# Sample attention with the softmax weights stationary in four column groups and the value pages moving

### What is the reference?

```python
DEC_BATCH, DEC_SEQ, PAST_LEN, PAGE_SIZE = 8, 4, 256, 128
DIFF_HEADS, DIFF_DQK, DIFF_DV = 4, 64, 128

def block(qb, qp):
    s = jnp.einsum('bqhd,bkhd->bhqk', qb, k).astype(jnp.float32) * scale
    s = jnp.where(k_pos[None, :] <= qp[:, None], s, -jnp.inf)
    a = jax.nn.softmax(s, axis=-1).reshape(B, H, 2, qb.shape[1], Lk)
    w = a[:, :, 0] - lam * a[:, :, 1]
    return jnp.einsum('bhqk,bkhv->bqhv', w, v32)
...
# in each of the 2 layers, for the samples:
past_k = cache_k[l][page_table].reshape(bs, past_len, 2 * DIFF_HEADS, DIFF_DQK)
past_v = cache_v[l][page_table].reshape(bs, past_len, DIFF_HEADS, DIFF_DV)
k_all = jnp.concatenate([past_k, k_d], axis=1)
v_all = jnp.concatenate([past_v, v_d], axis=1)
attn = _diff_attention(q_d, k_all, v_all, pos, k_pos, lam)
```

### Which lines change?

In the value stage the operands trade places. The weights of one sequence and head are now stationary: 16 columns (4 sequences by 4 tokens), of which only the own sequence's 4 are not zero, so that all sequences of a group add up in one accumulator. Head `hd` writes partitions 32·hd to 32·hd+15, that is its own column group, and the 128 value columns of the page move. `d_wTz` holds these blocks for a page; two memsets at each layer's first group make the zeros, behind the wait for the group's scores and for the stores that used the same memory. The output has tokens on the partitions, so that it is copied to SBUF (`d_o`), turned once per group by TensorE, and copied to `oraw`. The small matmul that signalled the end of the stage becomes a wait of TensorE for its own last page and a semaphore increment.

```diff
--- before.py
+++ after.py
@@ -248,9 +248,11 @@
         t = a_T.again()
         d_qbd = t.put("d_qbd", [P, DEC_BATCH, HEADS, 2, DEC_SEQ * HEADS])
         d_es = t.put("d_es", [P, 2 * PAGE + NS])
-        d_wTs, d_wTn = t.put("d_wTs", [P, PAGES, 4, HEADS, DEC_SEQ]), t.put("d_wTn", [NS, 4, HEADS, DEC_SEQ])
+        d_wTn, d_o = t.put("d_wTn", [NS, HEADS, NS]), t.put("d_o", [P, DV])
         d_nm, d_l, d_rc = t.put("d_nm", [P, 2]), t.put("d_l", [P, 2]), t.put("d_rc", [P, 2])
-        d_V = a_VM.again().put("d_V", [P, 4, HEADS * DV])
+        WB = 4 * HEADS * 4 * DEC_SEQ
+        t = a_VM.again()
+        d_V, d_wTz = t.put("d_V", [P, 4, HEADS * DV]), t.put("d_wTz", [P, PAGES * WB + 4 * DEC_SEQ])
         t = a_MG.again()
         d_kr = t.put("d_kr", [P, 4, HEADS, P])
         d_KT = t.put("d_KT", [P, HEADS, PAGES * PAGE])
@@ -368,7 +370,7 @@
 
 
         s.qbd_ready, s.ss_ps, s.ss_nm, s.ss_e, s.ss_w = signals("qbd_ready ss_ps ss_nm ss_e ss_w")
-        s.st_ps, s.st_red, s.sp_ps, s.sp_copied = signals("st_ps st_red sp_ps sp_copied")
+        s.st_ps, s.st_red, s.sp_ps, s.sp_sb, s.sp_tok, s.sp_copied = signals("st_ps st_red sp_ps sp_sb sp_tok sp_copied")
 
 
         s.u_lin, s.u_sig, s.first_done, s.u_mul = signals("u_lin u_sig first_done u_mul")
@@ -1575,6 +1577,9 @@
                         if g == 0:
                             dve.wait_ge(s.e_ready, 2 * PT * HEADS)
                             dve.wait_ge(s.w_ready, PT * HEADS)
+                            dve.wait_ge(s.kstore, 16 * 5)
+                            step(dve.memset(d_wTz[:, :], 0.0))
+                            step(dve.memset(d_wTn[:, :, :], 0.0))
                         dve.tensor_reduce(d_nm[:, 0:1], M[:, 0, 0:2 * PAGE + NS], AX.X, ALU.max, negate=True).then_inc(s.ss_nm, 1)
                         dve.wait_ge(s.ss_e, g + 1)
                         step(dve.reciprocal(d_rc[:, 0:1], d_l[:, 0:1]))
@@ -1583,14 +1588,19 @@
                         dve.wait_ge(s.st_ps, g + 1)
 
                         for pg in range(PAGES):
-                            v = M[:, 1, pg * P:(pg + 1) * P].rearrange("p (j h c t) -> p (j h) t c", j=4, h=HEADS, c=2)
-                            step(dve.tensor_reduce(d_wTs[:, pg, :, :, :].rearrange("p j h t -> p (j h) t"), v, AX.X, ALU.add))
-                        v = M[0:NS, 1, 2 * P:3 * P].rearrange("p (j h c t) -> p (j h) t c", j=4, h=HEADS, c=2)
-                        dve.tensor_reduce(d_wTn[:, :, :, :].rearrange("p j h t -> p (j h) t"), v, AX.X, ALU.add).then_inc(s.st_red, 1)
+                            v = M[:, 1, pg * P:(pg + 1) * P].rearrange("p (j h c t) -> p j h t c", j=4, h=HEADS, c=2)
+                            own = d_wTz[:, pg * WB:(pg + 1) * WB + 4 * DEC_SEQ].rearrange("p (j z) -> p j z", j=4)
+                            own = own[:, :, 0:WB // 4].rearrange("p j (h q) -> p j h q", h=HEADS)[:, :, :, 0:DEC_SEQ]
+                            step(dve.tensor_reduce(own, v, AX.X, ALU.add))
+                        v = M[0:NS, 1, 2 * P:3 * P].rearrange("p (j h c t) -> p j h t c", j=4, h=HEADS, c=2)
+                        own = d_wTn[:, :, 0:4 * DEC_SEQ].rearrange("p h (j t) -> p j h t", j=4)
+                        dve.tensor_reduce(own, v, AX.X, ALU.add).then_inc(s.st_red, 1)
                         outputs(2)
                         dve.wait_ge(s.sp_ps, g + 1)
+                        dve.tensor_copy(d_o[:, :], M[:, 0, 2 * PAGE + NS:2 * PAGE + NS + DV]).then_inc(s.sp_sb, 1)
+                        dve.wait_ge(s.sp_tok, g + 1)
                         dve.tensor_copy(oraw[2][:, :, SEQ + 16 * g:SEQ + 16 * (g + 1)],
-                                        M[:, 0, 2 * PAGE + NS:2 * PAGE + NS + 64].rearrange("p (h t) -> p h t", h=HEADS)
+                                        M[:, 1, 3 * P:4 * P].rearrange("p (h t) -> p h t", h=HEADS)[:, :, 0:4 * DEC_SEQ]
                                         ).then_inc(s.sp_copied, 1)
                     outputs(2 * 16 - outputs.n)
                     outputs()
@@ -1705,8 +1715,8 @@
                         pe.wait_ge(s.st_red, g + 1)
                         base = 2 * PAGE + NS
                         for hd in range(HEADS):
-                            pe.matmul(M[:, 0, base + 16 * hd:base + 16 * (hd + 1)], dv[0:NS, PT, hd, :], d_wTn[:, :, hd, :],
-                                      start=(hd == 0), stop=False, skip_group_check=True)
+                            pe.matmul(M[32 * hd:32 * (hd + 1), 0, base:base + DV], d_wTn[:, hd, :], dv[0:NS, PT, hd, :],
+                                      start=True, stop=False, skip_group_check=True)
                         for j in range(4):
                             for pg in range(PAGES):
                                 n = PAGES * (4 * g + j) + pg
@@ -1714,12 +1724,16 @@
                                 if pg:
                                     fill(1)
                                 for hd in range(HEADS):
-                                    c0 = base + 16 * hd + DEC_SEQ * j
-                                    mm = pe.matmul(M[:, 0, c0:c0 + DEC_SEQ], d_V[:, n % 4, hd * DV:(hd + 1) * DV],
-                                                   d_wTs[:, pg, j, hd, :], start=False, stop=(j == 3 and pg == 1),
+                                    c0 = pg * WB + (HEADS * j + hd) * 4 * DEC_SEQ
+                                    mm = pe.matmul(M[32 * hd:32 * hd + 4 * DEC_SEQ, 0, base:base + DV], d_wTz[:, c0:c0 + 4 * DEC_SEQ],
+                                                   d_V[:, n % 4, hd * DV:(hd + 1) * DV], start=False, stop=(j == 3 and pg == 1),
                                                    skip_group_check=True)
                                 mm.then_inc(s.v_used, 1)
-                        pe.matmul(M[0:1, 1, 500:502], ones[:, 0:1], ones[:, 0:2], start=True, stop=True).then_inc(s.sp_ps, 1)
+                        pe.wait_ge(s.v_used, PAGES * 4 * (g + 1))
+                        pe.sem_inc(s.sp_ps, 1)
+                        fill(1)
+                        pe.wait_ge(s.sp_sb, g + 1)
+                        pe.transpose(M[:, 1, 3 * P:4 * P], d_o[:, :], ident[:, :]).then_inc(s.sp_tok, 1)
                     fill(2 * 48 - fill.n)
                     branch_pe(pe, 2, fill)
 
```

### What does the profiler show before the change?

One profiled execution on the slowest core, in us unless ns is written; L12 is line 12 of the kernel. 1 busy time (PEld: TensorE's weight loads), 2 busy tenths in 40 slices (PEclk: granted clock), 3 DMA queues, 4 the chain that ended last, 5 costly groups with the idle time before them and its releaser, 6 DMA issues. The chain is left out here.

```text
span 2554.7 us, 43509 instructions
## 1 busy us (share of the span) xinstructions
PE 2359.1 (92%) x17974; PEld 2263.6 (89%) x17974; DVE 1067.4 (42%) x1289; ACT 690.3 (27%) x1006; POOL 1051.9 (41%) x472
## 2 busy tenths in 40 slices
PE   4989898989999999999969998978999999999996
PEld 3978797878899999999968988977898999999995
DVE  3173653641335443312534537356224444342236
ACT  3130313322214222222232131233222332222222
POOL 3444344432454444344344443434336444444431
PEclk9999899998999999999989999989899999999998
DMA  3522315223332332223135141331332323232221
GB/s 99 143 58 61 75 50 107 63 76 91 92 116 85 91 88 84 77 87 100 34 95 130 51 97 40 53 113 55 100 113 70 114 87 90 83 88 77 89 85 43
DMA packets 370870, 213.87 MB, mean 84 GB/s; under 512 B 34290, under 2 KB 356950, under 8 KB 370210
## 3 DMA queue, kind: packets, MB, share of 16 engines
q1 hardware_dynamic: 369186, 205.11, 29.3%
q10 hardware_dynamic: 1536, 6.69, 0.7%
HBM read 195.88 MB, written 15.88 MB: 83 GB/s over the span
## 5 line engine op out<-in xcount | busy, mean ns | idle before, releaser
L536 PE MATMUL G<-xH,wH 128*128 128x272 f32 x3616 | 789.6, 300 | 76.0 <-DVE xL L596 43.0
L536 PE MATMUL G<-xH,wL 128*128 128x272 f32 x3616 | 761.9, 293 | 0.0
L536 PE MATMUL G<-xL,wH 128*128 128x272 f32 x3616 | 760.9, 293 | 0.0
L536 PEld LDWEIGHTS G<-xH,wH 128*128 128x128 f32 x3616 | 581.2, 193 | 106.7 <-issue 54.2
L528 POOL TENSOR_TENSOR wL<-raw,wH 128x1024 fp32r<-128x1024 f32 (+2 forms) x186 | 421.3, 2265 | 599.1 <-ACT wH L1851 290.4
L536 PEld LDWEIGHTS G<-xL,wH 128*128 128x128 f32 x3616 | 583.3, 193 | 0.0
L536 PEld LDWEIGHTS G<-xH,wL 128*128 128x128 f32 x3616 | 579.4, 194 | 0.0
L481 POOL TENSOR_TENSOR wH<-raw,ones 128x1024 fp32r<-128x1024 f32 x120 | 234.3, 1953 | 698.0 <-PE G L536 691.9
L484 POOL TENSOR_TENSOR wL<-raw,wH 128x1024 fp32r<-128x1024 f32 x120 | 301.7, 2514 | 9.4
L465 ACT ACTIVATE wH<-raw 128x1024 fp32r<-128x1024 f32 (+2 forms) x116 | 105.5, 911 | 375.6 <-PE G L536 344.4
L1851 ACT ACTIVATE wH<-raw 128x1024 fp32r<-128x1024 f32 x82 | 87.0, 1061 | 325.8 <-PE G L536 325.8
(11 more groups left out here) (345 smaller groups left out, 3043.3 us busy)
## 6 DMA issues: line engine op xcount, KB each, us to landing
raw<-in_w_in SPq DMA_DIRECT2D x72, 512.0 KB, 3.8
raw<-in_w_gate SPq DMA_DIRECT2D x48, 512.0 KB, 3.8
raw<-in_w_ffn_gate SPq DMA_DIRECT2D x44, 512.0 KB, 3.8
raw<-in_w_ffn_up SPq DMA_DIRECT2D x44, 512.0 KB, 3.8
raw<-in_w_branch SPq DMA_DIRECT2D x24, 512.0 KB, 3.5
raw<-in_w_ffn_down SPq DMA_DIRECT2D x32, 384.0 KB, 3.3
raw<-in_w_ffn_down SPq DMA_DIRECT2D x32, 320.0 KB, 3.1
d_kr<-in_cache_k SPq DMA_DIRECT2D x32, 256.0 KB, 2.9
```

The source lines that it names most:

```text
L536: mm = pe.matmul(G[:, slot, half, 0:HALF], w[n % SPLIT][:, wk, :], x[:, xk, half * HALF:(half + 1) * HALF], start=(start and at == 0 and w ...
```

### How long did it take before?

| | |
|---|---|
| median of 3 runs | 2559.25 us (2553.18 to 2563.7) |
| profiled execution | 2556.49 us, span 2554.7 us |
| PE (matmul) busy | 2359.1 us, 92% |
| PEld (weight load) busy | 2263.6 us, 89% |
| DVE / ACT / POOL busy | 1067.4 / 690.3 / 1051.9 us |
| granted TensorE clock, mean | 0.955 of full |

### What was predicted before the run?

TensorE was taken to bound the changed stage, losing clock there rather than idling. From 2559 us, 19 off for clock, 6 off for cheaper passes and 3 added for costs gave 2537 us, range 2522 to 2557.

### Faster or slower?

New time over old: 0.9925, so faster.

| | before | after |
|---|---|---|
| median | 2559.25 us (2553.18 to 2563.7) | 2539.27 us (2534.52 to 2543.63) |
| profiled execution, span | 2554.7 us | 2537.5 us |
| PE busy | 2359.1 us | 2325.1 us |
| PEld busy | 2263.6 us | 2220.2 us |
| mean granted clock | 0.955 | 0.961 |

Five runs of each give a ratio of 0.9925, 95% interval 0.9903 to 0.9946: faster by 0.75%. The span is 17.2 us shorter, but TensorE's busy time fell by 34.0 us: about half of what it no longer does came back as idle time. Of that, 3.7 us are a wait elsewhere, for `B` (L690): 15.7 us here, 12.0 before, and between 6.8 and 15.7 in the profiles of the other runs, so it tells nothing of the change.

What follows compares the result with a forecast made beforehand.

Steps and rivals of the forecast that it cites:

- The clock, forecast at 18.6 us: First group's value stage in each layer: clock stays up with 128 columns moving, 23.7 to 14.4 us, 9.3 per layer.
- The price of a pass, forecast at 0.09 us: Value stage: a 128-column pass costs 0.11 us, 0.09 with column-group overlap; 72 passes in four groups save some 6 us.
- a value between no overlap and pairs: Value passes: no row showed column groups overlapping, so 0.09 us was taken, against 0.11 without overlap.
- The costs, forecast at 3 us: Added work: memsets and waits 0.7 us per layer; turn, copies and last-page wait 0.4 per group; together 3 us.
- The memsets ahead of the softmax: Between scores and softmax, where TensorE waits: first memset about 0.5 us, with the second and its waits 0.7 per layer.
- fill pieces hide most of the rest: End of each group: turn, copies and last-page wait add an estimated 0.4 us; fill pieces hide most of the rest.
- the other products keep their price: TensorE's products other than the value passes: price unchanged and their total fixed, so no term in the sum.
- the sum of 2537 us: Whole kernel: 2559 - 19 - 6 + 3 = 2537 us; faster by over 0.5% given 0.67.

### Why was the prediction right in the time, and where its terms were wrong?

The main cause of the measured 20 us is TensorE's clock in the value stage, which alone is worth as much. Beside it stand two terms that nearly cancel: the overlap of column groups, some 20 us less 5.5 for new waits, and some 13 us that are lost again behind the stage.

**The clock, forecast at 18.6 us: right.** The prediction said that the first group of each layer lost its clock where the passes streamed only 4 to 16 columns through each fresh 128-column load, and that with 128 streamed columns it would stay up. After the change the granted clock is 1.00 in that stage, which fell from 23.7 to 10.8 us. The kernel before with nothing changed but 128 columns streamed instead of 4 through the same loads (its sample output is then not the reference's) took 2535.96 us, 0.9921 of before (0.9905 to 0.9938). Its first group's stage was at 1.00 and lasted 14.3 us, 9.4 less. So the clock alone is worth as much as the whole change, and streaming 32 times as many columns cost nothing, since sixteen passes took 1.70 us either way. The idle time of 1.11 us ahead of that stage was still there, so it does not by itself bring the clock down. Four streamed columns do not by themselves either: the second group, with the same passes, kept 1.00 in the kernel before. Why is not settled; the idle time ahead of it was 0.27 us, and nothing was run on that.

**The price of a pass, forecast at 0.09 us, worth 6 us: mis-sized.** The prediction took a value between no overlap and pairs. Measured are 0.56 us for sixteen passes, 0.035 each, against 1.85 us, 0.12 each, for the same passes with all heads in one strip of 32 columns. Over 72 passes in each of four groups the passes give (0.106 - 0.035) x 288 = 20 us, from the 1.70 and 0.56 us for sixteen. Some 5.5 us of this goes to waits for value pages, new in the list of PE's waits (5.0 us of them ahead of the fill products). With all heads in one strip the kernel took 2554.6 us, 0.9989 of before, though its clock was at 1.00: without the overlap, the turn and what follows from it eat the clock's gain.

The Trainium skill, page "TensorEngine Tiling (Array Packing)", section "Performance Considerations", advises for a moving operand of 32 columns to swap the operands and use four column tiles; its table under "Overview" puts that at up to 4 times. This case, which moved 4 columns, stays within that: sixteen swapped passes take 1.92 us in one strip and 0.63 us in four, each with the end of its last pass, 3 times.

**The costs, forecast at 3 us: too high ahead of the stage, missed behind it.** The memsets ahead of the softmax were to cost 0.7 us in each layer; TensorE's wait there grew from 1.11 to 1.19 us only. The memsets took 0.50 and 0.17 us, but a multiplication of a single column on VectorE in the same chain took 0.16 us, where the first group of each layer had shown 1.00 before. That the two offset each other was not foreseen.

The step that failed is the one on the turn, "fill pieces hide most of the rest", and with it "the other products keep their price". Fill pieces do hide the turn, but their total is fixed, and the same pieces had been hiding something else. The turn at the end of each group takes one fill piece of 1.5 us ahead of the finished output, which so comes 2.3 us after the last pass. The finished output also releases the DMA queue for the third merge's weights, and from that signal to split weights takes 11 to 12 us. TensorE's remaining products last 9 us, where they lasted 12. So it waits 3.25 us in the first layer and 3.96 in the second, and then runs about 6 us at the 1.2 GHz level. In the first layer a lead of 15.4 us at the end of the second stage became one of 10.4 at the third merge. The shorter stage is not what makes this wait: with all heads in one strip, where the second group's stage was longer than before (15.4 against 14.3 us), it was there too, at 3.22 us.

With that one wait of the queue moved to the end of the scores, the changed kernel took 2529.2 us, 0.9889 of before, and in the first layer the stretch behind the stage was 6.3 us shorter, in the second 6.5, 13 us in all. In the kernel before the same move was worth nothing (0.9993, 0.9979 to 1.0007). The terms as measured, 18.6 and 20 less 5.5 and 13, come to some 20 us, as the whole does. So the clock was forecast for the right reason, but that the sum of 2537 us came out so near the measured 2539.27 is in part luck, because an overlap that was taken too small and a loss that was not foreseen cancelled.

### What carries over to other kernels?

A small moving operand can cost twice, in its own passes and in the clock of the products around it. Here the first group of each layer lost the clock and the second, with the same passes, did not, so look at the granted clock by stage before costing such a change. Streaming more columns through the same loads was worth the same 0.8% with a far smaller edit; but the kernel that showed it did not produce the attention's output, and a form that does was not run. Small stationary operands of independent heads belong in different column groups: here passes in one strip took three times as long. When a new step is hidden behind filler work, ask what that work was hiding already, and list what the stage's end signal releases: a load that was hidden by a microsecond before becomes a wait, and products at half the clock can follow it, as they did here.

### What was not expected of the hardware?

Eight passes of four heads, two per head in order, hold TensorE for 0.35 us (584.69 to 585.04, with the change of shape), though the two passes of a head share a strip; the overlap was more than the forecast allowed. The clock followed small things: in the first groups, a stage of 14.3 us at 1.00 became 23.7 us without one idle interval inside, by the mere width of what was streamed.

In the first group of each layer a VectorE operation on a single column, with two inputs, took 1.00 us before the change and 0.16 after it. In the kernel before it ended with GpSimd's split of a weight tile, at 583.25 against 583.24:

```profile
580.86 2.38 POOL L484 TENSOR_TENSOR wL<-raw,wH 128x1024 fp32r<-128x1024 f32 x1
```

```profile
582.25 1.00 DVE L1581 TENSOR_TENSOR d_rc<-d_rc,lam 128x1 f32<-128x1 f32 x1
```

The second layer shows the same (1832.49 and 1832.47). After the change the memsets push the operation to 581.75, and GpSimd's split ends at 581.82. That it waited for GpSimd fits both layers; no run moved it alone, so the cause is not shown. The memsets were nearly free here because they fell into this time.
